# Attention accumulators read in PSUM by the epilogue, and every store on SyncE's queue, in a hybrid GLA and differential-attention layer

## The edit

The accumulators of query tile 0 go to bank 5 and those of query tile 1 to bank 6. The two copies into `accS` are gone. The epilogue reads both denominators in one reciprocal from PSUM, and its two combining operations read the accumulators from PSUM; they write two new SBUF tiles, `t1` (one buffer) and `od` (two buffers in the prompt's pass), which each hold a slice for each query tile. The default queue of stores becomes SyncE's.

```diff
-        wring("accS", 1, [128, 516], F32)
+        wring("t1", 1, [128, 2, 128], F32); wring("od", 1 if smp else 2, [128, 2, 128], F32)
...
-    STORE_Q = _os9.environ.get("STOREQ", "pool")
+    STORE_Q = _os9.environ.get("STOREQ", "sp")
...
-    def attn_epilogue(nt, a1, a2, oc, hh, rd_tls):
+    def attn_epilogue(nt, bank, oc, hh, t_ap, o_ap, t_tl, o_tl):
+        a1 = bank.t[0:nt, 0:129]; a2 = bank.t[0:nt, 129:258]
+        sums = bank.t[0:nt, 0:258].rearrange("p (s n) -> p s n", s=2)[:, :, 128:129]
         sa = stat.next()
-        RECIP(sa.t[0:nt, 0:1], a1[:, 128:129], rd_tls, [sa])
-        RECIP(sa.t[0:nt, 1:2], a2[:, 128:129], rd_tls, [sa])
+        P.add("dve", lambda e: e.reciprocal(sa.t[0:nt, 0:2].rearrange("p (s n) -> p s n", s=2), sums), bl([bank]), bl([sa]),
+              cost=150.0)
         TT("dve", sa.t[0:nt, 2:3], sa.t[0:nt, 1:2], neg_lam.t[0:nt, 0:1], ALU.mult, [sa, neg_lam], [sa])
-        TS("dve", a1[:, 0:128], a1[:, 0:128], sa.t[0:nt, 0:1], None, ALU.mult, None, rd_tls + [sa], rd_tls)
-        STT("dve", a2[:, 0:128], a2[:, 0:128], sa.t[0:nt, 2:3], a1[:, 0:128], ALU.mult, ALU.add,
-            rd_tls + [sa], rd_tls)
-        SQ(oc.t[0:nt, 512 + hh * 128:512 + (hh + 1) * 128], oc, a2[:, 0:128], rd_tls, sa, sa.t[0:nt, 3:4])
+        TS("dve", t_ap, a1[:, 0:128], sa.t[0:nt, 0:1], None, ALU.mult, None, [bank, sa], [t_tl])
+        STT("dve", o_ap, a2[:, 0:128], sa.t[0:nt, 2:3], t_ap, ALU.mult, ALU.add, [bank, sa, t_tl], [o_tl])
+        SQ(oc.t[0:nt, 512 + hh * 128:512 + (hh + 1) * 128], oc, o_ap, [o_tl], sa, sa.t[0:nt, 3:4])
         rstd_from_ss(sa.t[0:nt, 3:4], 128.0, nt, sa.t[0:nt, 4:5], sa)
-        STT("dve", oc.t[0:nt, 512 + hh * 128:512 + (hh + 1) * 128], a2[:, 0:128], sa.t[0:nt, 4:5],
-            gsub8.t[0:nt, :], ALU.mult, ALU.mult, rd_tls + [sa, gsub8], [oc])
+        STT("dve", oc.t[0:nt, 512 + hh * 128:512 + (hh + 1) * 128], o_ap, sa.t[0:nt, 4:5],
+            gsub8.t[0:nt, :], ALU.mult, ALU.mult, [o_tl, sa, gsub8], [oc])
...
-                        idx = qt * 2 + s_
-                        bk, sl = idx // 3, idx % 3
+                        bk, sl = qt, s_
...
-            aS = W["accS"].next()
-            CP("dve", aS.t[:, 0:387], accb[0].t[:, 0:387], [accb[0]], [aS])
-            CP("dve", aS.t[:, 387:516], accb[1].t[:, 0:129], [accb[1]], [aS])
+            t_ = W["t1"].next(); o_ = W["od"].next()
             for qt in range(NQT):
-                i1, i2 = qt * 2, qt * 2 + 1
-                attn_epilogue(128, aS.t[:, i1 * 129:(i1 + 1) * 129], aS.t[:, i2 * 129:(i2 + 1) * 129], ocs[qt], hh, [aS])
+                attn_epilogue(128, accb[qt], ocs[qt], hh, t_.t[:, qt, :], o_.t[:, qt, :], t_, o_)
```

More of the change, by code:

```diff
@@ L1060, in sample_phase @@
                    False, True, [PTn, Vsn], [acc])
-            aS = W["accS"].next()
-            CP("dve", aS.t[0:nt, 0:258], acc.t[0:nt, 0:258], [acc], [aS])
-            attn_epilogue(nt, aS.t[0:nt, 0:129], aS.t[0:nt, 129:258], oc, hh, [aS])
+            t_ = W["t1"].next(); o_ = W["od"].next()
+            attn_epilogue(nt, acc, oc, hh, t_.t[0:nt, 0, :], o_.t[0:nt, 0, :], t_, o_)
         stage_wout(nt, oc, xs, T, NT)
```

## The program it belongs to

```python
s1 = einsum('bqhd,bkhd->bhqk', q[..., :64], k[..., :64]) * scale
s2 = einsum('bqhd,bkhd->bhqk', q[..., 64:], k[..., 64:]) * scale
mask = (k_pos[None, :] // 64) <= (q_pos[:, None] // 64)
bias = where(mask, -slopes * abs(q_pos - k_pos), -inf)
p = softmax(s1 + bias) - lam * softmax(s2 + bias)
o_d = einsum('bhqk,bkhv->bqhv', p, v)
...
o_d = rms(o_d, g_subln) * (1.0 - lam_init)      # per head, 128 wide
o = concatenate([o_g, o_d], axis=-1)
x = x + rms(o @ w_out, g_post_mix)
x = x + rms(square(relu(rms(x, g_pre_ffn) @ w_ff_up)) @ w_ff_down, g_post_ffn)
```

## Where the time went without the edit

| what | value |
|---|---|
| time, median of 3 runs (lowest to highest) | 4009.9 us (3819.4 to 4015.56) |
| the profiled execution: its own time, its span | 3826.15 us, 3824.6 us |
| cores of that execution | 3805.5 to 3824.6 us |
| granted TensorE clock, mean of the cores | 0.834 to 0.839 |
| TensorE busy | 2745.9 us (72%) |
| ScalarE busy | 1548.7 us (40%) |
| VectorE busy | 1266.9 us (33%) |
| GpSimd busy | 165.5 us (4%) |
| chain that ended last | PE 51%, ACT 16%, DVE 12%, issue 10%, DMA 8% |
| DMA issued by SyncE (q1) | 171.62 MB, 16.0% of 16 engines |
| DMA issued by GpSimd (q0) | 68.57 MB, 4.6% of 16 engines |

### One profiled run, no edit

The page is one execution under the profiler, slowest core; times in us unless marked ns, Lnnn a source line. Parts: engine busy times, 40 slices in busy tenths (PEclk is TensorE's granted clock), DMA queues, the critical chain, the costliest instruction groups (busy, mean ns, idle before and its releaser), DMA issues.

```text
span 3824.6 us, 58310 instructions; the slowest of 8 cores (3805.5 to 3824.6 us)
## 1 busy us (share of the span) xinstructions
PE 2745.9 (72%) x17070; PEld 1473.5 (39%) x17070; DVE 1266.9 (33%) x2842; ACT 1548.7 (40%) x3559; POOL 165.5 (4%) x352
## 2 busy tenths in 40 slices
PE   0666656676667667767667676767199999998996
PEld 0344323333334334334344343535144444444443
DVE  1221255554444433432423324141123223332231
ACT  1222234443455346447365564838123222322221
POOL 0100111111110000000000000000000000000000
PEclk9555666787888788888798898989599999999997
DMA  6544132233332110110100101012421211112010
GB/s 177 152 120 118 59 108 94 94 107 106 101 104 69 45 34 12 45 34 12 45 18 29 34 12 37 10 47 55 132 67 50 67 55 45 39 61 66 31 34 29
DMA packets 144039, 243.91 MB, mean 64 GB/s; under 512 B 13761, under 2 KB 81234, under 8 KB 143730
## 3 DMA queue, kind: packets, MB, share of 16 engines
q1 hardware_dynamic: 122674, 171.62, 16.0%
q0 software_dynamic: 21056, 68.57, 4.6%
HBM read 171.59 MB, written 68.55 MB: 63 GB/s over the span
## 4 chain that ended last, share of the span: by engine, by line
PE 51%; ACT 16%; DVE 12%; issue 10%; DMA 8%; SPq 1%; ACTq 1%; DVEq 0%; POOLq 0%; POOL 0%
PE bank L618 50%; ACT arena L633 13%; DVE arena L660 3%; DVE arena L645 3%; DVE arena L664 3%; ACT s_stat L633 2%; DVE arena L657 2%; DMA x1s<-arena 2%; DMA arena<-ck 2%; PE bank L622 2%; DMA arena<-win 1%; DVE arena L653 1%; ACT arena L644 1%; DMA arena<-cv 1%; SPq L677 1%
## 5 line engine op out<-in xcount | busy, mean ns | idle before, releaser
L618 PE MATMUL bank<-arena 128*128 128x512 bf16 (+6 forms) x14784 | 2553.2, 315 | 622.1 <-ACT arena L633 217.7
L618 PEld LDWEIGHTS bank<-arena 128*128 128x128 bf16 (+1 forms) x14784 | 1290.0, 105 | 1762.7 <-issue 1022.0
L633 ACT ACTIVATE arena<-bank,s_k_btab 128x512 bf16<-128x512 f32 x1088 | 717.8, 672 | 217.0 <-PE bank L618 183.1
L633 ACT ACTIVATE arena<-bank 128x256 f32<-128x256 f32 (+3 forms) x750 | 345.4, 468 | 1128.9 <-PE bank L618 869.7
L622 PE MATMUL bank<-s_k_ident,arena 128*128 128x128 bf16 (+2 forms) x1477 | 230.1, 262 | 393.9 <-issue 82.4
L645 DVE COPY arena<-bank 128x512 f32<-128x512 f32 (+4 forms) x345 | 180.0, 522 | 851.3 <-PE bank L618 606.2
L657 DVE TENSOR_TENSOR arena<-arena 128x512 bf16<-128x512 f32 (+5 forms) x422 | 301.6, 716 | 290.2 <-ACT arena L633 267.1
L622 PEld LDWEIGHTS bank<-s_k_ident,arena 128*128 128x128 bf16 (+2 forms) x1477 | 137.7, 116 | 461.4 <-issue 434.2
L644 ACT COPY arena<-bank 64x512 bf16<-64x512 bf16 (+5 forms) x215 | 116.8, 543 | 260.4 <-PE bank L618 145.2
L633 ACT ACTIVATE arena<-arena 128x128 bf16<-128x128 f32 (+3 forms) x202 | 111.9, 554 | 244.6 <-DVE arena L660 127.3
L657 DVE TENSOR_TENSOR s_stat<-s_stat 128x1 f32<-128x1 f32 (+1 forms) x66 | 10.4, 158 | 407.5 <-ACT arena L633 407.5
(11 more groups left out here) (72 smaller groups left out, 948.9 us busy)
## 6 DMA issues: line engine op xcount, KB each, us to landing
arena<-xp SPq DMA_DIRECT2D x64, 512.0 KB, 4.4
arena<-x1s SPq DMA_DIRECT2D x64, 512.0 KB, 4.1
arena<-ck SPq DMA_DIRECT2D x32, 512.0 KB, 5.6
arena<-cv SPq DMA_DIRECT2D x32, 512.0 KB, 5.1
arena<-wup SPq DMA_DIRECT2D x64, 256.0 KB, 2.7
x1s<-arena POOLq DMA_DIRECT2D x32, 512.0 KB, 5.4
arena<-wdn SPq DMA_DIRECT2D x64, 256.0 KB, 2.7
yp<-arena POOLq DMA_DIRECT2D x32, 512.0 KB, 4.9
```

Of the source, the lines that this page charges most:

```text
L618: return P.add("pe", lambda e: e.matmul(out, lhsT=lhsT, rhs=rhs, start=start, stop=stop, skip_group_check=skip), bl(rd), bl(wr), cost=c, l ...
L633: return P.add("act", lambda e: e.activation(out=out, in_=in_, func=func, **kw), bl(rd), bl(wr), cost=c)
```

## Forecast, written ahead of the run

The prediction took ScalarE's exponentials to bound the heads, VectorE's chain the head changes and group ends, and TensorE the MLP. 58 us lost less 35, 15 and 24 won gave -16 on 3826, so 3810 us, range 3725 to 3895.

## Timing with the edit

New time over old: 0.9853, so faster.

The changed kernel is faster by 1.5%: ratio 0.9853, 95% interval 0.983 to 0.9876. Its lowest time is 3765.57 us, that of before 3819.4 us. The medians of all executions (3926.64 us after, 3828.59 us before) stand the other way round only because more of the executions after had one die or both slowed down; the ratio leaves such executions out. The profiled execution after has a span of 3770.8 us, beside 3824.6 us.

A forecast was written before the change was run, and what follows sets the result against it.

The forecast's parts named there:

- 58 us lost at the changes of head: Change of head: bank 6 waits for the epilogue, next accumulation starts 2.4 us later, 1.2 us lost at each of 48.
- 35 us won at the ends of groups: End of a group: the transposes' 4.91 us wait for the epilogue shrinks by about 2.2 us, 16 times.
- 15 us won in the first groups: First groups, heads shorter than the epilogue: the single `accS` no longer holds the next head; an estimated 15 us won.
- 24 us won by faster stores: Residual's store, which the next square waits for: SyncE's faster landing saves about 1 us a tile for some 24 tiles.
- Inside a head ScalarE's exponentials set the pace.: Inside a head: ScalarE's exponentials are the limit; the sum has no term for this stretch.
- half of 2.4 us come back: Change of head: ScalarE does epilogue work in the gap and not later, so 1.2 us of the delay stays.
- the 2.2 us of the forecast: End of a group: copies' 0.95 us, one reciprocal and query tile 0's earlier end cut about 2.2 us.
- the forecast of -16: Whole kernel: 58 - 35 - 15 - 24 = -16 us on 3826, no change that counts.

## Looking back

### Why the prediction was wrong, and where it was right

The prediction was 3810 us, no change that counts, as the sum of four terms: 58 us lost at the changes of head, 35 us won at the ends of groups, 15 us won in the first groups, 24 us won by faster stores. Measured: ratio 0.9853 (0.983 to 0.9876), the span of the profiled execution 54 us shorter.

**Main cause of the outcome.** Two halves of equal size. The stores alone moved to SyncE gave 0.9922; the new epilogue with its banks alone gave 0.9923. The first is what it seems: the residual's store lands in 2.9 us and not 5.4, and the next tile's square, which needs the same staging buffer, no longer waits. The second is not what the diff says. The new epilogue wins 55 us at the ends of groups and loses 59 us at the changes of head, which cancel; what is left as gain is 28 us inside the heads, where the fixed order of TensorE's instructions changed as a side effect. That this order is worth something by itself was shown by giving it to the kernel before, with nothing else changed: the time fell from 3822 to 3828 us to 3744 to 3755 us, and the spacing of exponentials from 0.793 to 0.756 us. With this order in both, the new epilogue is slower than the copies by 1.7% (ratios 0.9896 and 0.9726).

**The step that failed: "Inside a head ScalarE's exponentials set the pace."** It was taken as a reason to leave the inside of the heads out of the sum. The exponential's own 0.67 to 0.69 us was not the limit. In the kernel before, inside a late head, exponentials followed one another in 0.76 us, each starting 0.10 us (median) after TensorE's last product on the probability buffer that it was to overwrite, a closed loop through both engines for each of the two buffers. A product that comes one matmul earlier (two products, score, two products, score, in place of product, score, product, score, two products) cut that to 0.715 us. The trace of before had the loop in it: an exponential with a spacing longer than its duration and no idle time large enough to be printed. The source of the change could not show this term, as the order comes from the scheduler's own costs.

**Right in mechanism, right in size by luck: the loss at the changes of head.** 58 us were forecast, as 1.2 us at each of 48 changes. 59 us were measured, all of it in the groups from the fifth on, that is 1.6 us at each of 36 changes (the heads of the first four groups changed by less than 1 us in sum). The forecast said that the second query tile's combining operation would wait for the first one's last read, because `od` is one tile; with `od` split into a tile for each, TensorE's idle time for bank 6 fell from 1.37 to 0.32 us and the ratio to 0.9741. Three things were not in it. The exponentials stood still for 2.9 us on average at these changes, before for 0.7 us, where the forecast had half of 2.4 us come back. TensorE's granted clock was at 1.2 GHz for over 0.5 us of the first seven exponentials of each of the 36 heads, before of 2, which costs an estimated 25 us of the 59. And the new order shortens the starts of heads and the steps between them, which hid part of the loss: with the copies it took 25 and 14 us off them in the kernel before, and with the order inside the heads equal the new epilogue's heads are 96 us longer than those of the copies, not 59.

**Right in kind, short in size: the ends of groups.** 35 us were forecast for 16 ends and 15 us more for the first groups, together 50; 55 us were measured. In the group shown the transposes' wait fell from 4.91 to 2.70 us, the 2.2 us of the forecast; from the fourth group on an end is 2.8 us shorter on average (36 us in 13), and the first three gave 19 us. The reason given for the 15 us, that a single `accS` held the next head, was not tested.

**Right in kind, short in size: the stores.** 24 us were forecast, from a landing in 4.4 us as for a load of this size, at 24 tiles. It is 2.9 us. 27 us are seen between the epilogue's end and the next group's first exponential, and the kernel with the stores alone moved is 0.78% faster, 30 us. The base of the term was weak: of the 53.4 us of waits for that store in the trace before, only 11.3 us, 9 waits, lie in the stretch from 800 to 2600 us. The gain is larger than these waits: from the residual's sum to the next tile's square 26 us fewer passed with the stores alone moved, in 29 tiles. The nine late groups with such a wait account for 11 of these 26 us; how the store holds up the other tiles was not followed.

By size: of the 35 us between the forecast of -16 and the -51 of the mixing pass, 27 us lie inside the heads (+58 forecast, +31 measured, of which -28 is the pace), 5 at the ends, 3 at the stores.

### What to carry to other kernels

When a program's order is fixed by a scheduler with costs of its own, an edit anywhere changes the order elsewhere: compare the order of the bottleneck loop before the time is ascribed to the edit, and pin the order (here by making two matmuls one unit) in both versions before they are compared. A copy out of an accumulator is cheap if it frees the bank for the next user; reading the bank in place pays where nothing waits for it, as at the end of a group (55 us won here), and loses where the next user does (59 us). And such a pause costs more than its length if TensorE's granted clock falls behind it, so read the clock at the stage itself: the means of the mixing pass, 0.82 and 0.81, hide it. A dependence tracker by whole tiles makes two halves of a tile wait for each other, here through another engine: a tile for each half took the ratio from 0.9853 to 0.9741, level with the kernel that keeps the copies and has the new order (0.9726).

### What the runs showed of the hardware that was not expected

- A store of 512 KB issued by SyncE landed in 2.9 us, faster than a load of the same size from the same queue (4.1 us), and than the same store issued by GpSimd (5.4 us). GpSimd's issue began 0.60 us after its input was ready, SyncE's 0.08 us (medians of 24 stores).
- Two exponentials of 128x512 whose inputs are both ready start about 0.59 us apart though each lasts 0.69 us (a length of 1.27 us for the two at 2230.11 in the kernel after); in the kernel before, where each waits for TensorE, they start 0.76 us apart. The Trainium skill, "ScalarE: Activation LUTs", section "What ACT_TABLE_LOAD costs", says that activations back to back overlap by about 93 ns; this trace agrees, with 2 x 0.69 - 1.27 = 0.11 us. So an exponential that has to wait loses the overlap as well.
- TensorE's granted clock fell to 1.2 GHz behind short pauses. In the kernel after, TensorE idled 0.34 and 1.37 us at the change of head shown, and the clock was at the lower level for over 0.5 us of the first seven exponentials of each of 36 heads; in the kernel before in 2 of 36, and with the copies and the paired order in 1 of 36. Exponentials then start 0.88 us apart where they start 0.72. The clock does not explain the gain, since the kernel after has more of the lower level; it took part of the gain away, an estimated 25 us.
